# A streaming encoder's intake: raw token rows transposed, root factors multiplied in afterwards, one square in three on VectorE, conditioning rows requested by ScalarE

**Profile.** One profiled execution on the slowest core, in us unless ns is written; L12 is line 12 of the kernel. 1 busy time (PEld: TensorE's weight loads), 2 busy tenths in 40 slices (PEclk: granted clock), 3 DMA queues, 4 the chain that ended last, 5 costly groups with the idle time before them and its releaser, 6 DMA issues.

```text
span 1739.8 us, 22559 instructions
## 1 busy us (share of the span) xinstructions
PE 1688.9 (97%) x8681; PEld 1355.6 (78%) x8681; DVE 765.5 (44%) x1585; ACT 562.9 (32%) x926; POOL 382.9 (22%) x501
## 2 busy tenths in 40 slices
PE   3999999999999999999999999999999998999998
PEld 2899997777876766667678888888788876888987
DVE  4664443212245545545633434745554106655442
ACT  4221121111134434444431224415322126444442
POOL 2111111211133333342332224404210000110000
PEclk9999999999999999999999999999999999999999
DMA  9545545563466777677662311242222726432201
GB/s 301 186 147 174 186 144 195 177 219 129 167 183 187 241 210 229 184 219 242 216 228 67 121 37 37 85 151 74 87 90 94 208 97 190 137 120 99 74 25 37
DMA packets 137004, 260.76 MB, mean 150 GB/s; under 512 B 16931, under 2 KB 60095, under 8 KB 136898
## 3 DMA queue, kind: packets, MB, share of 16 engines
q1 hardware_dynamic: 104114, 167.23, 30.6%
q0 software_dynamic: 32784, 92.08, 15.7%
HBM read 178.83 MB, written 80.43 MB: 149 GB/s over the span
## 4 chain that ended last, share of the span: by engine, by line
PE 88%; DVE 4%; issue 2%; ACT 2%; DMA 1%; POOL 0%; SPq 0%; DVEq 0%; POOLq 0%
PE trunk_ps L1113 37%; PE in_ps_o L537 12%; PE in_ps_o L533 11%; PE tail_ps L2013 6%; PE tail_ps L2004 4%; PE tail_ps L1971 3%; PE trunk_ps L1156 3%; PE trunk_ps L1140 3%; PE tail_ps L1981 2%; PE trunk_ps L1217 1%; PE tail_ps L1939 1%; PE in_ps_o L558 1%; PE trunk_ps L1151 1%; DVE room L1546 1%; PE trunk_ps L1227 1%
## 5 line engine op out<-in xcount | busy, mean ns | idle before, releaser
L1113 PE MATMUL trunk_ps<-w_hi,hT_hi 128*128 128x512 f32 x1008 | 411.1, 408 | 0.0
L1113 PE MATMUL trunk_ps<-w_hi,hT_lo 128*128 128x512 f32 x1008 | 400.9, 398 | 0.0
L1113 PE MATMUL trunk_ps<-w_lo,hT_hi 128*128 128x512 f32 x1008 | 397.8, 395 | 0.0
L1113 PEld LDWEIGHTS trunk_ps<-w_hi,hT_hi 128*128 128x128 f32 x1008 | 189.7, 188 | 59.3 <-issue 17.6
L1113 PEld LDWEIGHTS trunk_ps<-w_lo,hT_hi 128*128 128x128 f32 x1008 | 189.8, 188 | 49.3 <-issue 5.0
L1113 PEld LDWEIGHTS trunk_ps<-w_hi,hT_lo 128*128 128x128 f32 x1008 | 189.5, 188 | 44.6
L210 DVE TENSOR_TENSOR w_lo<-w_raw,w_hi 128x1024 fp32r<-128x1024 f32 x76 | 96.5, 1271 | 114.0 <-ACT w_hi L198 108.5
L533 PE MATMUL in_ps_o<-hT_hi,w_hi 128*128 128x384 f32 x384 | 130.6, 340 | 0.4 <-DVE hT_lo L664 0.4
L533 PE MATMUL in_ps_o<-hT_hi,w_lo 128*128 128x384 f32 x384 | 129.1, 336 | 0.0
L533 PE MATMUL in_ps_o<-hT_lo,w_hi 128*128 128x384 f32 x384 | 129.0, 336 | 0.0
L537 PE MATMUL in_ps_o<-w_hi,hT_hi 128*128 128x512 f32 x288 | 114.4, 397 | 0.0
(11 more groups left out here) (252 smaller groups left out, 2880.7 us busy)
## 6 DMA issues: line engine op xcount, KB each, us to landing
w_raw<-in_a_w_in SPq DMA_DIRECT2D x96, 256.0 KB, 3.4
room<-in_state_ret SPq DMA_DIRECT2D x64, 256.0 KB, 4.5
out_state_sample<-room POOLq DMA_DIRECT2D x64, 256.0 KB, 6.7
room<-in_b_ada_w SPq DMA_DIRECT2D x24, 512.0 KB, 6.6
scratch_qkT<-room POOLq DMA_DIRECT2D x48, 192.0 KB, 2.2
scratch_v_hi<-room POOLq DMA_DIRECT2D x36, 256.0 KB, 2.6
scratch_v_lo<-room POOLq DMA_DIRECT2D x36, 256.0 KB, 3.1
scratch_o<-room POOLq DMA_DIRECT2D x36, 256.0 KB, 3.4
```

The source lines that it names most:

```text
L1113: ins = pe.matmul(ps[:, bank, :], h[:, k, t * P:(t + 1) * P], w[:, (C0 + j) % 2, k, :], start=k + m == 0, stop=k == KT - 1 and m == 2)
```

**Starting point.**

| what | before |
|---|---|
| time, median of 3 runs | 1742.17 us (1738.56 to 1743.38) |
| span of the profiled execution | 1739.8 us |
| TensorE matmul busy | 1688.9 us (97%) |
| TensorE weight loads busy | 1355.6 us (78%) |
| VectorE busy | 765.5 us (44%) |
| ScalarE busy | 562.9 us (32%) |
| GpSimd busy | 382.9 us (22%) |
| mean granted TensorE clock | 0.999 |

**Reference program.**

```python
def rms_norm(x, g):
    xf = x.astype(F32)
    y = xf * lax.rsqrt(jnp.mean(xf * xf, axis=-1, keepdims=True) + EPS)
    return (y * g.astype(F32)).astype(x.dtype)

def ada_mod(c, w, b):
    return jax.nn.silu(c) @ w + b

def modulate(x, g, shift, scale):
    return rms_norm(x, g) * (1 + scale[:, None, :]) + shift[:, None, :]
...
    shift, scale, gate = jnp.split(ada_mod(c, ada_w, ada_b), 3, axis=-1)
    h = modulate(x, norm_g, shift, scale)
    b, L = x.shape[0], x.shape[1]
    q, k, v, g = jnp.split(h @ w_in, [RET_QK_W, 2 * RET_QK_W, 2 * RET_QK_W + RET_VW], axis=-1)
```

**Change tried.** The token rows are no longer multiplied by their reciprocal roots before the transposes. Three matmuls for each group of three tiles spread the roots over all partitions, along the tokens (`spread_roots`), and ScalarE copies them to SBUF (`spread_out`). After the transposes the prompt part is computed as (row x scale) x root, in three pieces of 384, 384 and 256 tokens; the shift is added when the high part is made (a bias of ScalarE's activation) and again in the low part; the sample part has one more multiplication. VectorE squares tiles 2, 5 and 8, ScalarE the six others. The conditioning rows, the identity and the fold table are requested by ScalarE's DMA queue and no longer by SyncE's ahead of the token rows. In the first pass of the loop, step 0 comes before the second block of conditioning matmuls, and the low part of tile 1 before that block's rows. GpSimd's first two weight splits wait for the last roots and not for the scaled rows. The counts of the semaphores follow (left out below).

```diff
+        last_roots = sb("last_roots", [P, NB3])
+        root_rows = [xs[:, 0, 0:NB3], view(room, TILES * D + 4 * TOKENS + CW + BR, NB3), last_roots[:, :]]
...
+
+        def roots_of(g):
+            return ps_t[:, 2, P:P + NB3] if g == 1 else ps_side[:, 0:NB3]
...
             ada_block(0)
-            sp.wait_ge(*c_cleared)
-            sp.dma_start(c_rows[0:DEC_BATCH], dr["c_sample"]).then_inc(c_in, 16)
-            sp.dma_start(c_rows[DEC_BATCH:DEC_BATCH + 1], dr["c_prompt"]).then_inc(c_in, 16)
-            sp.dma_start(pr.ident[:, :], pr.table["ident"]).then_inc(c_in, 16)
-            sp.dma_start(fold, pr.table["fold"]).then_inc(c_in, 16)
             for t in range(TILES):
                 sp.dma_start(xv[:, t], x_rows(t)).then_inc(x_in[t // 3], 16)
             load_sub(pr, sp, chunks[0], 0, 0)
...
-            pool.wait_ge(*x_scaled)
+            pool.wait_ge(*inverted[2])
             for sub in range(2):
                 split_lo(pr, pool, 0, 0, sub)
...
                 if t % 3 == 0:
                     act.wait_ge(x_in[t // 3], 48)
-                if t >= 2:
-                    act.wait_ge(*square_of[t - 2])
-                act.activation(ps_o[:, 2 * (t % 2):2 * (t % 2) + 2, :], xv[:, t].rearrange("p (a c) -> p a c", a=2), ACT.Square, accum_out=stat[:, 0, t:t + 1]).then_inc(rooted, 1)
+                if t >= 3:
+                    act.wait_ge(*square_of[t - 3])
+                act.activation(ps_o[:, 2 * (t % 3):2 * (t % 3) + 2, :], xv[:, t].rearrange("p (a c) -> p a c", a=2), ACT.Square, accum_out=stat[:, 0, t:t + 1]).then_inc(rooted, 1)
...
+            def spread_out(g):
+
+                act.wait_ge(*roots_spread[g])
+                if g == 0:
+                    act.wait_ge(*rows_out[0])
+                act.copy(root_rows[g], roots_of(g)).then_inc(rooted, 1)
+
+            act.wait_ge(*c_cleared)
+            act.dma_start(c_rows[0:DEC_BATCH], dr["c_sample"]).then_inc(c_in, 16)
+            act.dma_start(c_rows[DEC_BATCH:DEC_BATCH + 1], dr["c_prompt"]).then_inc(c_in, 16)
+            act.dma_start(pr.ident[:, :], pr.table["ident"]).then_inc(c_in, 16)
+            act.dma_start(fold, pr.table["fold"]).then_inc(c_in, 16)
             act.wait_ge(c_in, 64)
             act.activation(c_silu, c_rows, ACT.Silu).then_inc(rooted, 1)
-            for t in range(TILES):
+            for t in (0, 1, 3):
                 squares(t)
-                if t in (3, 6):
-                    root(t // 3 - 1)
+            root(0)
+            squares(4)
+            squares(6)
+            root(1)
+            spread_out(0)
+            squares(7)
             root(2)
+            spread_out(1)
+            spread_out(2)
             for sub in range(2):
                 split_hi(pr, act, 0, 0, sub)
             for d in range(KT):
                 act.wait_ge(ht_ready, d + 1)
-                act.copy(hT_hi[:, d, :], ht[:, d % 2, :]).then_inc(hi_done, 1)
+                act.activation(hT_hi[:, d, 0:SEQ], ht[:, d % 2, 0:SEQ], ACT.Identity, bias=pr.mod_b[0][:, d, DEC_BATCH:])
+                act.copy(hT_hi[:, d, SEQ:TOKENS], ht[:, d % 2, SEQ:TOKENS]).then_inc(hi_done, 1)
                 if d in (2, 4):
...
@@ -500,6 +521,8 @@
                 pe.wait_ge(ada_in[m % 2], 64 * (m // 2 + 1))
                 if m:
                     pe.wait_ge(*mods_out[m - 1])
+                if m == 1:
+                    pe.wait_ge(*spread[2])
                 for e in range(2):
                     for j in range(4):
                         ins = pe.matmul(ps_side[BR * j:BR * (j + 1), :], pr.cT[:, 4 * e + j, :], pr.ada[m % 2][:, 4 * e + j, :],
...
+            def spread_roots(g):
+
+                pe.wait_ge(*inverted[g])
+                if g == 0:
+                    pe.wait_ge(*mods_out[0])
+                if g == 2:
+                    pe.wait_ge(*spread[0])
+                for t in range(3 * g, 3 * g + 3):
+                    ins = pe.matmul(roots_of(g)[:, t % 3 * P:(t % 3 + 1) * P], pr.rstd[:, t:t + 1].to_broadcast([P, P]), pr.ident[:, :], start=True, stop=True)
+                ins.then_inc(ada_done, 1)
+
             def turn(d):
 
                 if d == 0:
-                    pe.wait_ge(*x_scaled)
+                    for g in range(3):
+                        pe.wait_ge(x_in[g], 48)
+                    pe.wait_ge(*spread[1])
...
+            for g in range(3):
+                spread_roots(g)
             for m in range(4):
                 turn(2 * m)
                 if m:
                     step(2 * m - 1)
                 turn(2 * m + 1)
+                if m == 0:
+                    step(0)
                 if m < 3:
                     ada(m + 1)
                 else:
                     pe.wait_ge(*mods_out[3])
                     for k in range(KT - 2):
                         products(0, AHEAD, k)
-                step(2 * m)
+                if m:
+                    step(2 * m)
                 if m < 3:
                     fold_rows(m + 1)
             step(KT - 1)
...
-            def scaled_rows(g):
+            def roots(g):
 
                 part = slice(3 * g, 3 * g + 3)
+                t = 3 * g + 2
+                dve.wait_ge(x_in[g], 48)
+                dve.tensor_tensor_reduce(hT_lo[:, KT - 1, 0:D], xv[:, t], xv[:, t], 1.0, 0.0, ALU.mult, ALU.add, stat[:, 0, t:t + 1]).then_inc(prepared, 1)
+                dve.wait_ge(*last_squared[g])
                 dve.wait_ge(*squared[g])
                 dve.tensor_scalar(stat[:, 1, part], stat[:, 0, part], 1.0 / D, EPS, ALU.mult, ALU.add).then_inc(prepared, 1)
                 dve.wait_ge(*root_of[g])
                 dve.reciprocal(pr.rstd[:, part], stat[:, 2, part]).then_inc(prepared, 1)
-                dve.wait_ge(*inverted[g])
-                for t in range(3 * g, 3 * g + 3):
-                    dve.tensor_scalar(xv[:, t], xv[:, t], pr.rstd[:, t:t + 1], None, ALU.mult).then_inc(prepared, 1)
...
-                smp = z[:, SEQ:TOKENS].rearrange("p (b s) -> p b s", b=DEC_BATCH)
+                if d == 0:
+                    for g in range(3):
+                        dve.wait_ge(*spread[g])
+                smp = z[:, SEQ:TOKENS]
+                by_stream = lambda a: a.rearrange("p (b s) -> p b s", b=DEC_BATCH)
                 per = [m[:, d, 0:DEC_BATCH].rearrange("p (b o) -> p b o", o=1).to_broadcast([P, DEC_BATCH, DEC_SEQ]) for m in (A, B)]
-                dve.tensor_tensor(smp, ps_t[:, 2, 0:P].rearrange("p (b s) -> p b s", b=DEC_BATCH), per[0], ALU.mult).then_inc(samples_done, 1)
-                dve.tensor_scalar(z[:, 0:SEQ].rearrange("p (a c) -> p a c", a=2), ps_t[:, 0:2, :], A[:, d, DEC_BATCH:], B[:, d, DEC_BATCH:], ALU.mult, ALU.add)
-                dve.wait_ge(samples_done, d + 1)
-                dve.tensor_tensor(smp, smp, per[1], ALU.add).then_inc(ht_ready, 1)
+                src = ps_t[:, :, :].rearrange("p a c -> p (a c)")
+                cut = [slice(0, NB3), slice(NB3, 2 * NB3), slice(2 * NB3, SEQ)]
+                dve.tensor_tensor(by_stream(smp), by_stream(src[:, SEQ:TOKENS]), per[0], ALU.mult).then_inc(samples_done, 1)
+                dve.scalar_tensor_tensor(z[:, cut[0]], src[:, cut[0]], A[:, d, DEC_BATCH:], root_rows[0], ALU.mult, ALU.mult)
+                dve.wait_ge(samples_done, 2 * d + 1)
+                dve.tensor_tensor(smp, smp, root_rows[2][:, NB3 - P:NB3], ALU.mult).then_inc(samples_done, 1)
+                dve.scalar_tensor_tensor(z[:, cut[1]], src[:, cut[1]], A[:, d, DEC_BATCH:], root_rows[1], ALU.mult, ALU.mult)
+                dve.scalar_tensor_tensor(z[:, cut[2]], src[:, cut[2]], A[:, d, DEC_BATCH:], root_rows[2][:, 0:NB3 - P], ALU.mult, ALU.mult)
+                dve.wait_ge(samples_done, 2 * d + 2)
+                dve.tensor_tensor(by_stream(smp), by_stream(smp), per[1], ALU.add).then_inc(ht_ready, 1)
 
             def low(d):
 
                 dve.wait_ge(hi_done, d + 1)
-                dve.tensor_tensor(hT_lo[:, d, :], ht[:, d % 2, :], hT_hi[:, d, :].bitcast(F32), ALU.subtract).then_inc(h_ready, 1)
+                dve.scalar_tensor_tensor(hT_lo[:, d, 0:SEQ], ht[:, d % 2, 0:SEQ], pr.mod_b[0][:, d, DEC_BATCH:], hT_hi[:, d, 0:SEQ].bitcast(F32), ALU.add, ALU.subtract)
+                dve.tensor_tensor(hT_lo[:, d, SEQ:TOKENS], ht[:, d % 2, SEQ:TOKENS], hT_hi[:, d, SEQ:TOKENS].bitcast(F32), ALU.subtract).then_inc(h_ready, 1)
...
             for g in range(3):
-                scaled_rows(g)
+                roots(g)
             for m in range(4):
                 modulated(2 * m)
                 low(2 * m)
                 modulated(2 * m + 1)
+                if m == 0:
+                    low(1)
                 if m < 3:
                     rows(m + 1)
-                low(2 * m + 1)
+                if m:
+                    low(2 * m + 1)
                 if m < 3:
                     mods(m + 1)
```

(12 more changed lines are left out.)

**Estimate beforehand.** TensorE was taken to set the pace of nearly the whole span, VectorE's chain that of the channel-tile loop. 1.4 us gained and 2.7 lost made about 1 us slower: 1742.5 us, range 1737 to 1748.

**Outcome.** Slower: a run takes 0.67% more time than it did.

| what | before | after |
|---|---|---|
| time, median (6 runs each) | 1741.12 us (1738.56 to 1743.38) | 1754.21 us (1750.89 to 1754.58) |
| ratio, 95% interval | | 1.0067 (1.0056 to 1.0078) |
| span of the profiled execution | 1739.8 us | 1752.4 us |

The account below looks back on a forecast made before the run.

Parts of the forecast that it names:

- The forecast's sum: Whole kernel: 1.4 us gained at the start, 2.7 lost in the channel-tile loop, about 1 us slower, inside the spread.
- GpSimd's overlap: GpSimd's splits overlap more of VectorE's small operations and stretch them, some 0.8 us a tile; about 1749 us; slower 0.08.
- the strongest way to slower: GpSimd's splits stretching more of VectorE's small operations, some 0.8 us a tile, time about 1749; slower given 0.08.
- the transposes begin at about 28.3, 2.6 us gained, and 1.4 of it reaches the loop: Start: scaling replaced by three small matmuls and copies; transposes at about 28.3 instead of 30.98, about 1.4 us reaching the loop.
- step 0 (the first products) moves into the hole ahead of the second conditioning block: First pass: products begun at 41.04 fill the hole; conditioning comes later, next transposes wait, leaving about 1.4 of 2.6 us.
- VectorE needs 0.9 us more for a pair of channel tiles: Channel-tile loop, paced by VectorE at 9.7 us a pair: 0.9 us more each, 2.7 us over the three pairs left.
- The terms named for a tile: Loop, per tile: modulation from some 1.75 to about 2.05 us; low half and ScalarE's copy about 0.1 more each.
- the earlier requests give at most half a microsecond: Start, token-row loads: second group lands at 20.08, last at about 24; earlier requests gain at most half a microsecond.
- The reason given, that only bytes in the same queue decide when they land: Token-row loads at the start: only bytes in the same queue decide when the groups land, one about every 4 us.

**Why the prediction was wrong.**

The forecast was no change (1742.5 us, 1737 to 1748). Measured were 1754.2 us, against 1741.1 before. The forecast's sum, 1.4 us gained and 2.7 lost, would have given 1743.5 from the 1742.2 of before; the difference changes nothing.

**The main cause.** The multiplication by the reciprocal roots was moved from the start into the loop over channel tiles, whose pace VectorE sets. There it brought small operations that wait for GpSimd, and a longer chain. With the roots left out of the loop, and all else of the change kept, the kernel took 1741.6 us: all of the loss is gone. The largest part are the waits for GpSimd. With GpSimd's four weight subtractions replaced by clearings, which read nothing, the changed kernel took 1745.5 us and the kernel before, treated alike, 1740.1: of 13.1 us apart, 7.7 went. With the order of the first pass put back as well it took 1742.4: another 3.1 (put back alone, 5.0, so that the two losses are in part the same). The last 2.3 us are no more than the spread of these differences, as the kernel before took 1741.1 to 1742.6 beside them; by the rows they are the longer chain less what the early start gained.

**Step that failed first: GpSimd's overlap was priced as a remote case.** The prediction named it as the strongest way to slower (more of VectorE's small operations stretched, some 0.8 us a channel tile; 1749 us), but its sum held nothing for it, and it sized a stretch by the rows of before (1.02 to 1.14 us for 0.28). Those were short, as these rows of the kernel before show:

```profile
49.22 2.60 POOL L210 TENSOR_TENSOR w_lo<-w_raw,w_hi 128x1024 fp32r<-128x1024 f32 x1 [10.68 <-ACT w_hi L198]
...
50.95 1.02 DVE L659 TENSOR_TENSOR room<-room,mod_b 128x128 f32<-128x128 f32 x1
```

VectorE's wide operation read PSUM then and ran beside the subtraction (1.33 us, as elsewhere), 1.7 us of which had passed when the small one came. The changed kernel has two more operations per tile with both inputs in SBUF: the sample rows times their roots, and the second piece of the low part, behind a gap into which GpSimd's subtraction slips (it starts at 52.41, while the first piece runs until 52.69). Three times they waited for nearly a whole subtraction, 2.15, 2.44 and 2.44 us, and the last sum of channel tile 0, an operation of before, took 1.51. Taking 0.28 off each, the waits are 7.4 us, in the kernel before 2.35. In the changed kernel a stretched operation ends some 0.15 us after GpSimd's (52.61 + 2.44 = 55.05; 52.41 + 2.49 = 54.90). With each subtraction cut into eight, nothing left out, the operation took 0.55 and the kernel 1748.2 us. The Trainium skill has this on the page SBUF — State Buffer, section "Who interferes with whom": a VectorE instruction with two SBUF inputs contends with a GpSimd instruction that reads SBUF, not with one that only writes, and the one that comes second is blocked for the whole of the other. The traces agree where VectorE comes second: 0.28 beside a clearing, 0.55 with the subtraction cut into eight, 2.44 whole, and operations that read PSUM are not stretched (the 384-column ones have 0.6 us throughout).

**Forecast: the transposes begin at about 28.3, 2.6 us gained, and 1.4 of it reaches the loop.** The first half was nearly right: 29.08 instead of 30.98, 1.9 us; VectorE began 2.7 us earlier, as the nine transposes took 1.39 us in this execution and 2.18 before. Nothing reached the loop: VectorE's modulation of tile 0 (scale, roots, shift) took 5.2 us instead of 2.1 and ended where it had ended before (35.75, 35.80), and tile 2 began 2.6 us late.

**Forecast: step 0 (the first products) moves into the hole ahead of the second conditioning block, which comes later.** The direction was seen, the price was not. TensorE's granted clock was at 0.50 (1.2 GHz) there, and step 0 took 4.1 us instead of 2.2; the conditioning, on which tile 2 hangs, stood behind it. With the order of the first pass put back alone, tile 2 began at 44.5 instead of 47.9 us, the loop ended 2.9 us earlier, and the time was 1749.2 us. The wait for GpSimd alone does not explain the low clock: with the order put back TensorE idled 4.6 us behind the same stall at a clock of 1.00, and with the clearings alone, where the stall is gone, step 0 took 4.1 us all the same.

**Forecast: VectorE needs 0.9 us more for a pair of channel tiles (one pass of the loop), 2.7 in all.** Mis-sized, right in kind. The terms named for a tile, 0.30 for the modulation, 0.1 for the low part and 0.1 for ScalarE's copy, already make 1.0 a pair. Without GpSimd's subtractions a pair takes 10.4 us against 9.0, so 1.4, and 4.2 us over three pairs. The modulation costs 0.39 more a tile (2.13 for 1.74): the new product of 384 columns takes 0.61 us and not the 0.56 assumed. ScalarE's high part costs 0.19: with a bias its 1024 columns take 1.15 us, as long as the plain 1152 did before, and the 128 more come on top, so that VectorE waits 1.41 us instead of 1.22. The low part in two pieces takes 0.1 us more, as forecast.

**Forecast: the earlier requests give at most half a microsecond.** The size was right; they gave nothing. The conditioning rows were requested 0.8 us earlier (2.06 for 2.89) and used at 11.71 instead of 11.66; the token rows were requested 1.7 us earlier (2.89 for 4.61) and their second group landed at 20.35 instead of 20.08. The reason given, that only bytes in the same queue decide when they land, is not borne out: four requests left that queue and the rows came no earlier. The Trainium skill has this on the page Trainium Kernel Development and Optimization, section "Key Constraints": transfers issued from several engines run on the same DMA engines, and only the issue time is saved. The traces agree: earlier requests, no earlier landing.

What stays open: the profiled executions are 12.6 us apart, of which 9.7 are there at the end of the loop. Of the rest, 2.0 us come at one place near 504 us (below), and no run here tells whether that place belongs to the change. Nor does a run tell why TensorE's clock fell at the start in some executions and not in others.

**What to carry to other kernels.**

Before an operation with two SBUF inputs is put on VectorE's critical chain, look for what GpSimd does at that time: it can cost nearly as much as GpSimd's whole instruction, so an operation of 0.28 us took 2.44. If the two must overlap, cut GpSimd's instruction into pieces: eight pieces brought back 6 us here with nothing left out. Operations that read PSUM ran unstretched beside it; moving an input there was not tried as a remedy. And work taken off the start is no gain when it comes back in a loop that the same engine paces: 1.4 us more for each of three pairs of tiles is more than the 2.7 us by which VectorE began earlier.

**What was not expected of the hardware.**

The granted clock of TensorE did not follow its waits. In the changed kernel TensorE idled for 5.3 us behind VectorE, the clock went from 1.00 to 0.50 in that stretch, and the next twelve products took 4.1 us instead of 2.2. With the order of the first pass put back it idled 4.6 us at the same place and in the kernel before 10.2 us ahead of the first transposes, and the clock stayed at 1.00 both times; with GpSimd's subtractions replaced by clearings its waits were 2.2 and 1.7 us and the clock fell. In the kernel before with the same clearings it fell in the idle time ahead of the transposes. One trace of each kernel does not tell what decides it.

The granted clock fell once more far from the change. In the profiled execution of the changed kernel (start and end of a window and its length, busy us and count of PE, PEld, DVE, ACT and POOL, then the granted clock, the DMA share and GB/s):

```profile
499.00:503.80 4.80, 2.64 (x14) 1.89 (x13) 2.10 (x5) 2.05 (x3) 2.23 (x6) 1.00 0.90 195
503.80:508.00 4.20, 4.14 (x13) 3.39 (x14) 0.22 (x1) 1.11 (x1) 0.00 (x0) 0.59 1.07 398
```

After a wait of 2.2 us for a load (1.8 in the kernel before) six matmuls took 2.76 us there instead of 1.61; with the wait and the matmuls behind, the two kernels are 2.0 us further apart after it. The profiled executions with the order put back and with the clearings took 1.61 and 1.62 us for the six matmuls, after waits of 2.3 and 2.2 us, that of the kernel before with clearings 2.18 after 2.6: here too the wait alone does not decide. How often the fall comes in the runs that the medians are taken from was not seen.
